# A state space branch with two batches' doublings staggered, and row tiles loaded ahead of the parameter steps

## The diff under test

In the first stage the loads of tiles 0 and 1 and of the norm's scales are issued before those of the decay's parameters. VectorE does the variance and the root of tile 0 inside the rotary angles, and the decay's angles and powers have become generators that are advanced a step or a few after parts of tiles 1 to 11. The transpose of the parameters on TensorE is one group after tile 0, on another PSUM bank. GpSimd issues the weights of the queries, keys and values after tile 0 has landed, those of u after the second tile, and builds its tables from tile 11 on, three steps for each tile in place of two.

In the second stage a pass does levels 0 to 3 of batch p and levels 4 to 6 of batch p-1 in turns, with the outputs of batch p-2 between them, so there are 18 passes in place of 17. The order of the filter tables is changed to fit, u has four buffers in place of three, and the doubling's semaphore is one for each of the two PSUM banks. The work of a batch is the same, and so is the number of units.

```diff
@@ -120,26 +120,25 @@
 def a_sp(k, t):
     sp = k.sp
-    k.d_ident.up(sp.dma_start(out=k.ident_f[:], in_=k.cident), 16)
-    k.d_pos.up(sp.dma_start(out=t.pos_i[:], in_=k.pos.rearrange("o (k j) -> (o k) j", j=32)), 16)
-    k.d_pos.up(sp.dma_start(out=t.invf[:], in_=k.cinv), 16)
-    for d in range(2):
-        for ri, src in enumerate((k.lam_re, k.lam_im)):
-            for hlf in range(2):
-                k.d_par.up(sp.dma_start(out=t.lt[:, d, ri, hlf * 64:(hlf + 1) * 64], in_=src[d]), 16)
-    k.d_par.up(sp.dma_start(out=t.dtt[:].rearrange("p d g -> p (d g)"), in_=k.log_dt.rearrange("(o d) g -> o (d g)", o=1).partition_broadcast(128)), 16)
     def load(i):
         if i >= 4:
             sp.wait_ge(k.q_hb.s, i - 3)
             sp.wait_ge(k.a_sq.s, i - 3)
         k.d_x[i % 4].up(sp.dma_start(out=t.xt[i % 4][:, :], in_=k.x_v[i]), 16)
+    k.d_pos.up(sp.dma_start(out=t.pos_i[:], in_=k.pos.rearrange("o (k j) -> (o k) j", j=32)), 16)
+    k.d_pos.up(sp.dma_start(out=t.invf[:], in_=k.cinv), 16)
     load(0)
+    k.d_g.up(sp.dma_start(out=k.gpre[:], in_=col_view(k.pre_norm), allow_slow_non_contiguous=True), 16)
     load(1)
-    k.d_g.up(sp.dma_start(out=k.gpre[:], in_=col_view(k.pre_norm), allow_slow_non_contiguous=True), 16)
     k.d_g.up(sp.dma_start(out=t.g3[:, 0:2], in_=col_view(k.q_norm), allow_slow_non_contiguous=True), 16)
     k.d_g.up(sp.dma_start(out=t.g3[:, 2:3], in_=col_view(k.kv_norm), allow_slow_non_contiguous=True), 16)
+    k.d_par.up(sp.dma_start(out=t.dtt[:].rearrange("p d g -> p (d g)"), in_=k.log_dt.rearrange("(o d) g -> o (d g)", o=1).partition_broadcast(128)), 16)
+    for d in range(2):
+        for ri, src in enumerate((k.lam_re, k.lam_im)):
+            for hlf in range(2):
+                k.d_par.up(sp.dma_start(out=t.lt[:, d, ri, hlf * 64:(hlf + 1) * 64], in_=src[d]), 16)
+    k.d_ident.up(sp.dma_start(out=k.ident_f[:], in_=k.cident), 16)
     load(2)
     load(3)
     for i in range(4, NT + 11):
...
     k.d_wq.up(pool.dma_start(out=t.wv[:].rearrange("p (h c) -> p h c", c=64), in_=kvv[:, :, 64:128]), 16)
-    k.d_wu.up(pool.dma_start(out=t.wa[:, :, 0:512], in_=k.w_in_v[:, :, O_U:O_U + 512]), 16)
-    for i in range(2):
-        k.q_ms.up(pool.memset(t.lats[i][:, 384:448], 0.0))
-        k.q_ms.up(pool.memset(t.Vst[i][:, :, :, 64:65], 1.0))
 def a_pool(k, t):
...
     for i in range(NT):
         hb(i)
-        if i >= 2:
-            next(pw, None)
-            next(pw, None)
+        if i == 1:
+            k.d_wu.up(pool.dma_start(out=t.wa[:, :, 0:512], in_=k.w_in_v[:, :, O_U:O_U + 512]), 16)
+        if i >= 11:
+            for _ in range(3):
+                next(pw, None)
     for _ in pw:
         pass
     pool.wait_ge(S.s, S.n)
-def a_dve_tables(k, t):
+def a_dve_tables(k, t, var, root_x):
     v, S, at = k.dve, k.v_set, k.at
...
         S.up(cp(out=ki, in_=tmp))
@@ -270,12 +272,21 @@
         S.up(cp(out=tmp, in_=ki))
         S.up(ts(out=dst, in0=src, scalar1=shift, scalar2=None, op0=ALU.add))
         own()
+        if meanwhile is not None:
+            meanwhile(0)
         S.up(stt(out=dst, in0=tmp, scalar=-C1, in1=dst, op0=ALU.mult, op1=ALU.add))
         own()
         S.up(stt(out=dst, in0=tmp, scalar=-C2, in1=dst, op0=ALU.mult, op1=ALU.add))
         own()
         S.up(ts(out=dst, in0=dst, scalar1=-math.pi, scalar2=math.pi, op0=ALU.max, op1=ALU.min))
+    lo, hi = slice(0, 64), slice(64, 128)
+    for T1, T2, e0, s2 in ((k.P1, k.P2, {0: 31, 1: 0}, 1.0), (k.Q1, k.Q2, {0: 0, 1: 32}, -1.0)):
+        for d in range(2):
+            S.up(v.memset(T1[lo, d, e0[d]], 1.0))
+            S.up(v.memset(T1[hi, d, e0[d]], 0.0))
+            S.up(v.memset(T2[lo, d, e0[d]], 0.0))
+            S.up(v.memset(T2[hi, d, e0[d]], s2))
     v.wait_ge(k.d_pos.s, 32)
     S.up(cp(out=t.pos_f[:], in_=t.pos_i[:]))
     own()
...
@@ -283,75 +294,94 @@
     own()
     reduce_turn(t.as_, t.ang, t.at_, t.ai, 0.0)
     at["rsin"] = S.n
-    reduce_turn(t.ac, t.ang, t.at_, t.ai, math.pi / 2)
+    var(0)
+    reduce_turn(t.ac, t.ang, t.at_, t.ai, math.pi / 2, root_x)
     at["rcos"] = S.n
-def a_dve_params(k, t):
+def a_dve_angles(k, t):
     v, S, at = k.dve, k.v_set, k.at
     tt, ts, cp, stt = v.tensor_tensor, v.tensor_scalar, v.tensor_copy, v.scalar_tensor_tensor
-    def own():
-        v.wait_ge(S.s, S.n)
-    for d in range(2):
-        for ri, dst in enumerate((t.lr, t.li)):
-            v.wait_ge(k.p_lam.s, 2 * d + ri + 1)
-            k.v_lam.up(cp(out=dst[:, d, :], in_=k.PS[2][:, 0:32]))
...
+    k.v_lam.up(cp(out=t.lr[:], in_=lam[:, :, 0]))
+    k.v_lam.up(cp(out=t.li[:], in_=lam[:, :, 1]))
+    yield
     v.wait_ge(k.a_dt.s, 1)
-    v.wait_ge(k.v_lam.s, 4)
+    v.wait_ge(k.v_lam.s, 2)
     S.up(tt(out=t.tA[:], in0=t.lr[:], in1=t.dtt[:], op=ALU.mult))
     at["lamdt"] = S.n
     S.up(tt(out=t.tE[:], in0=t.li[:], in1=t.dtt[:], op=ALU.mult))
...
@@ -386,7 +416,6 @@
 def a_dve(k, t):
     v = k.dve
     tt, ts, cp = v.tensor_tensor, v.tensor_scalar, v.tensor_copy
-    a_dve_tables(k, t)
...
-    a_dve_params(k, t)
-    var(0)
-    root_x(0)
+    a_dve_tables(k, t, var, root_x)
     var(1)
-    root_x(1)
     v.wait_ge(k.d_g.s, 48)
     hT(0)
     var(2)
+    root_x(1)
     v.wait_ge(k.a_rope.s, 4)
+    angles, powers = a_dve_angles(k, t), a_dve_powers(k, t)
+    def more(i):
+        if 1 <= i < 5:
+            next(angles, None)
+        elif i >= 6:
+            next(powers, None)
...
@@ -450,6 +486,8 @@
             if j % 4 == 0 and b >= 2:
                 v.wait_ge(k.d_krs[b % 2].s, 16 * (b // 2))
             k.v_kr.up(cp(out=t.krT[b % 2][64:96, cs], in_=t.PLT[64:96, 384:512]))
+        if i < 12:
+            more(i)
         if i + 2 < NT:
             root_x(i + 2)
         if i + 1 < NT:
...
@@ -503,7 +543,14 @@
             k.v_u.up(cp(out=t.ust[bu % 2][:, i % 4, :], in_=k.PS[1][:, :]))
         if i + 3 < NT:
             var(i + 3)
+        if i == 4:
+            for _ in angles:
+                pass
+        elif i < 12:
+            more(i)
         if i == NT:
+            for _ in powers:
+                pass
             matrices()
     for ct in range(4):
         v.wait_ge(k.p_ct.s, ct + 1)
...
+    sq(0)
+    root_x(0)
+    sq(1)
     a.wait_ge(k.v_set.s, k.at["rsin"])
     k.a_rope.up(a.activation(out=t.ss[:, :, 0:16], in_=t.as_, func=AF.Sin))
     k.a_rope.up(a.activation(out=t.ss[:, :, 16:32], in_=t.as_, func=AF.Sin, scale=-1.0))
     a.wait_ge(k.v_set.s, k.at["rcos"])
     k.a_rope.up(a.activation(out=t.cc[:, :, 0:16], in_=t.ac, func=AF.Sin))
     k.a_rope.up(a.activation(out=t.cc[:, :, 16:32], in_=t.ac, func=AF.Sin))
-    a.wait_ge(k.v_set.s, k.at["lamdt"])
-    k.a_dt.up(a.activation(out=t.dec[:], in_=t.tA[:], func=AF.Exp))
-    for n in range(2):
-        dst = (t.sn, t.cs_)[n]
-        a.wait_ge(k.v_set.s, k.at["lamsin%d" % n])
-        k.a_sc.up(a.activation(out=dst[:], in_=dst[:], func=AF.Sin))
-    for i in range(3):
-        sq(i)
-        if i < 2:
-            root_x(i)
+    root_x(1)
+    sq(2)
     for i in range(NI + 1):
+        if i == 1:
+            a.wait_ge(k.d_par.s, k.d_par.n)
+            k.a_dt.up(a.activation(out=t.dtt[:], in_=t.dtt[:], func=AF.Exp))
+        if i == 5:
+            a.wait_ge(k.v_set.s, k.at["lamdt"])
+            k.a_dt.up(a.activation(out=t.dec[:], in_=t.tA[:], func=AF.Exp))
+            for n in range(2):
+                dst = (t.sn, t.cs_)[n]
+                a.wait_ge(k.v_set.s, k.at["lamsin%d" % n])
+                k.a_sc.up(a.activation(out=dst[:], in_=dst[:], func=AF.Sin))
         if i + 2 < NT:
             root_x(i + 2)
...
@@ -652,13 +695,20 @@
             pe.wait_ge(k.v_hT.s, i + 1)
             if i == 0:
                 pe.wait_ge(k.d_wa.s, 16)
-                pe.wait_ge(k.v_lam.s, 4)
             for kk in range(8):
                 inst = pe.matmul(PS[2][:, 0:416], lhsT=t.hT[b % 3][:, kk, (i % 4) * 128:(i % 4 + 1) * 128], rhs=t.wa[:, kk, 512:928], start=(kk == 0), stop=(kk == 7))
             k.p_lat.up(inst)
         if i + 1 < NT:
             xT(i + 1)
+        if i == 0:
...
@@ -796,27 +848,44 @@
-    g = [("g", 0, 0, 3), ("g", 0, 1, 3), ("f", 0, 0, 3), ("k", 0, 0, 3), ("e", 0, 0, 4)]
-    for b in range(NB):
-        nxt, prv = b + 1 < NB, b >= 1
-        for lv in range(7):
-            g += [("l", b, lv, 2)]
-            if lv < 2 and nxt:
-                g += [("g", b + 1, lv, 3)]
-            if lv in (2, 3) and prv:
-                g += [("y", b - 1, lv - 2, 4)]
-            if lv == 4 and nxt:
-                g += [("f", b + 1, 0, 3)]
-            if lv == 5 and nxt:
-                g += [("k", b + 1, 0, 3)]
-            if lv == 6 and nxt:
-                g += [("e", b + 1, 0, 4)]
+    g = [("g", 0, 0, 3), ("g", 0, 1, 3)]
+    for p in range(NB + 1):
+        a, b, nxt, prv = p < NB, p >= 1, p + 1 < NB, p >= 2
+        if b:
+            g += [("l", p - 1, 3, 2)]
+        if a:
+            g += [("e", p, 0, 4)]
+        if nxt:
+            g += [("g", p + 1, 0, 3)]
+        if a:
```

(212 more changed lines are left out.)

111 lines of the change are left out of this document (43 added, 68 removed).

## What the kernel has to compute

```python
h = rms_norm(x, pre_norm)
u_ssm, z_ssm, c_q, c_kv, k_rope, z_mla, q_mem, z_mem, gate_logits = split(h @ w_in)
# state space branch: 32 groups, 16 channels, 64 complex states, two directions
a = exp((lam_re + i * lam_im) * exp(log_dt))          # the decay of each state
s = scan(s[t] = a * s[t-1] + bb @ u[t]);  y = d * u + re(c @ s), summed over directions
y_ssm = gelu(y) * sigmoid(gelu(y) @ glu_w + glu_b)
y_mla = softmax(q @ k.T * 96**-0.5) @ v               # 8 heads, q and k of 64+32, v of 64
y_mem = softmax(q_mem @ k_mem.T * 128**-0.5) @ v_mem  # 4 heads, 256 memory rows
merged = sum(sigmoid(gates[b]) * ((silu(z_b) * y_b) @ w_branch[b]) for b in range(3))
out = x + rms_norm(merged @ w_out, post_norm)
```

## The kernel as it stood

| | |
|---|---|
| median of 3 executions | 2323.61 us (2322.81 to 2407.72) |
| the profiled execution, its own time | 2341.31 us |
| its span, the slowest core | 2339.0 us |
| spans of the eight cores | 2295.5 to 2339.0 us |
| TensorE busy | 2057.1 us (88%) |
| ScalarE busy | 1554.6 us (66%) |
| VectorE busy | 1094.9 us (47%) |
| GpSimd busy | 716.9 us (31%) |
| first stage, roughly | 0 to 350 us |
| second stage, roughly | 350 to 950 us |

### One profiled run, no edit

The page is one execution under the profiler, slowest core; times in us unless marked ns, Lnnn a source line. Parts: engine busy times, 40 slices in busy tenths (PEclk is TensorE's granted clock), DMA queues, the critical chain, the costliest instruction groups (busy, mean ns, idle before and its releaser), DMA issues.

```text
span 2339.0 us, 53339 instructions; the slowest of 8 cores (2295.5 to 2339.0 us)
## 1 busy us (share of the span) xinstructions
PE 2057.1 (88%) x17768; PEld 1131.7 (48%) x17768; DVE 1094.9 (47%) x1746; ACT 1554.6 (66%) x2148; POOL 716.9 (31%) x590
## 2 busy tenths in 40 slices
PE   1788866787878788899999999999999999999997
PEld 0444433454555455455555555555555554444443
DVE  4677756888888772131231133123113313434343
ACT  2556527786788798787787787788777875323232
POOL 2666515565666541001201110120111012131313
PEclk9778778998999899999999999999999999999999
DMA  6497545656766573843453363355336334444433
GB/s 111 121 162 204 129 124 121 111 101 105 131 114 112 108 129 87 245 144 99 134 162 99 109 190 96 95 146 151 98 108 188 98 95 133 120 149 127 139 111 102
DMA packets 241716, 298.69 MB, mean 128 GB/s; under 512 B 129136, under 2 KB 169200, under 8 KB 234736
## 3 DMA queue, kind: packets, MB, share of 16 engines
q1 hardware_dynamic: 186224, 257.54, 40.9%
q0 software_dynamic: 55232, 37.75, 9.8%
HBM read 260.28 MB, written 64.82 MB: 139 GB/s over the span
## 4 chain that ended last, share of the span: by engine, by line
PE 52%; DMA 2%; DVE 2%; issue 1%; POOL 1%; SPq 1%; ACT 0%; DVEq 0%; POOLq 0%; ACTq 0%
PE psp L1865 22%; PE psp L1409 11%; PE psp L1905 7%; PE psp L1423 6%; PE psp L1914 4%; DMA att<-Qd 2%; PE psp L1871 1%; DVE actT L1698 1%; PE psp L1877 1%; DVE ygm L1696 1%; PE psp L1898 1%; POOL mergedT L1767 0%; DMA out<-ot 0%; SPq L1551 0%; DVE mtb L1713 0%
## 5 line engine op out<-in xcount | busy, mean ns | idle before, releaser
L1375 ACT ACTIVATE att<-psp 128x1024 bf16<-128x1024 f32 x1024 | 1040.3, 1026 | 313.1 <-PE psp L1409 302.6
L1865 PE MATMUL psp<-hTc,wr 128*128 128x512 bf16 x2560 | 663.1, 380 | 8.7 <-DVE actT L1693 4.7
L1409 PE MATMUL psp<-att 96*128 96x512 bf16 x2048 | 628.8, 388 | 40.2 <-DMA att<-Qd 19.8
L1423 PEld LDWEIGHTS psp<-att 128*128 128x128 bf16 x8192 | 384.3, 99 | 181.3 <-issue 28.7
L1423 PE MATMUL psp<-att 128*128 128x65 bf16 x8192 | 427.3, 196 | 5.1 <-ACT Oraw L1383 4.2
L1865 PEld LDWEIGHTS psp<-hTc,wr 128*128 128x128 bf16 x2560 | 247.4, 97 | 306.7 <-issue 14.3
L1762 POOL TENSOR_TENSOR mt<-mt,mtb 128x512 f32<-128x512 f32 x64 | 81.1, 1267 | 838.3 <-DVE mtb L1713 838.3
L1713 DVE SCALAR_TENSOR_TENSOR mtb<-th,psp 128x512 f32<-128x512 bf16 x128 | 88.0, 688 | 360.2 <-PE psp L1905 338.9
L1630 ACT ACTIVATE th<-psp,bgh 128x512 bf16<-128x512 f32 x192 | 131.4, 684 | 139.2 <-PE psp L1865 139.2
L1905 PE MATMUL psp<-actT,wbr 128*128 128x512 bf16 x768 | 210.4, 378 | 4.9 <-DVE actT L1698 4.9
L988 DVE TENSOR_TENSOR e<-psp,spw 128x1024 bf16<-128x1024 f32 x112 | 136.5, 1219 | 63.6 <-PE psp L1225 39.0
(11 more groups left out here) (266 smaller groups left out, 2598.8 us busy)
## 6 DMA issues: line engine op xcount, KB each, us to landing
wr<-wsc SPq DMA_DIRECT2D x320, 256.0 KB, 2.8
att<-Vd SPq DMA_DIRECT2D x64, 520.0 KB, 6.0
att<-Kd SPq DMA_DIRECT2D x64, 512.0 KB, 5.3
xr<-x SPq DMA_DIRECT2D x32, 512.0 KB, 4.8
out<-ot POOLq DMA_DIRECT2D x32, 512.0 KB, 6.2
xt<-x SPq DMA_DIRECT2D x24, 512.0 KB, 6.2
wsc<-w_in POOLq DMA_DIRECT2D x40, 256.0 KB, 7.8
hTd<-att SPq DMA_DIRECT2D x8, 1024.0 KB, 5.2
```

What stands on the lines that cost most here:

```text
L1375: k.a_exp.up(k.act.activation(out=k.ta.PT[n % 3], in_=k.PSP[n % 2][:, :], func=AF.Exp, scale=QSCALE))
L1409: inst = pe.matmul(k.PS[2 * (n % 2) + i], lhsT=t.KT[qi % 2][0:96, kt * 128:(kt + 1) * 128], rhs=t.QT[qi % 2][0:96, :], start=True, stop=True)
L1423: inst = pe.matmul(k.PS[4][:, j * 65:(j + 1) * 65], lhsT=t.PT[n % 3][:, i * 512 + j * 128:i * 512 + (j + 1) * 128], rhs=t.VA[qi % 2][:, 2 ...
L1865: inst = pe.matmul(out, lhsT=t.wr[w % W_RING][:, kk, :], rhs=hT[:, kk, :], start=(kk == 0), stop=(kk == 7))
```

## Forecast, written ahead of the run

VectorE was taken to bound the second stage, at 93% busy. 2324 us less 20 for the start and 42 for the state space branch gave 2262 us, 8 times in 10 between 2225 and 2302 us.

## Timing with the edit

Run time went down by 1.6%.

The change is faster by 1.6%: the ratio of its runs to those of the kernel before is 0.984, with a 95% interval of 0.9803 to 0.9877. Two of its four executions took 2281.53 and 2283.28 us, against 2315.94 to 2323.61 us before. In the other two, of 2370.24 and 2499.27 us, the cores of one die ran longer at a lower granted clock (0.85 to 0.92, where the other die had 0.97), so they and executions like them are left out of every ratio and comparison here, and the plain median of the four, 2326.76 us, shows no gain.

A forecast was written before the change was run, and what follows sets the result against it.

The forecast's parts named there:

- the start: Parameter steps ahead of the row tiles: 28 us gained, 8 us charged for steps moved between tiles, net 20 us.
- the state space branch: Second stage, beside the attention: no engine is full, covering waits in the doubling saves 42 us.
- The tile at the front: Start of the first stage: loading the tile first moves the first transpose from 47.82 to near 20 us, 28 us gained.
- What returns between the tiles: First stage: about 20 us of removed VectorE steps return between tiles, where VectorE has room; 8 us charged.
- The hand-over of the levels: Doubling: a second batch's level covers waits, in 410 us TensorE's 45.0 before matmuls, VectorE's 27.6 before levels.
- VectorE as the bound: Second stage, 400 to 880 us: VectorE at 93% busy takes 427 us for its 397.5 us, 53 less.
- discount from 53 to 42 us: Second stage: gain counted as 42 us, as the extra lead batch lengthens the end and GpSimd's products stay in the way.
- The last stage: The stage after the attention and state space branch: claimed unchanged.
- The way to the other side: Both stretches: VectorE queues behind other work, waits grow, the start's 20 us vanish; about 2372 us; slower by over 2% 0.04.

The follow-up runs named there:

- second stage alone: First-stage code of the kernel before, with the rest taken from the change; ratio 0.9874 to the kernel before.
- first stage alone: The change's code up to the end of the first stage, with the rest from the kernel before; ratio 0.9945 to the kernel before.

## Afterwards

### Why the prediction was right in its direction, and where its sizes were off

Forecast were 2262 us and a gain of 62 us: 20 from the start and 42 from the state space branch. Measured is a ratio of 0.984 to the time before, which is 37 us of 2323, and executions of 2282 us. That lies in the range given, 2225 to 2302 us, but a gain within 2% had only a chance of 0.30, where one over 2% had 0.66. The direction held, and so did both places of the gain; both sizes were too large, and what was said to bound the second didn't bound it. The main cause of the gain is the staggering of two batches' levels. With the change's second stage alone the kernel ran at a ratio of 0.9874, which is 29 us, and with its first stage alone at 0.9945, which is 13 us; with all of the change but the levels of a batch in a row again, at their old places, the second stage took 594.9 us in place of 560.1 (589.9 before), and the gain of that stage was gone. Stage times and starts are medians of the eight cores in the profiled execution, where no core is named.

**The tile at the front.** The prediction put the first transpose near 20 us. It starts at 16.0 us, from 48.2 before: 32 us in place of 28.

**What returns between the tiles.** The prediction moved some 20 us of VectorE's parameter steps between the tiles and charged 8 us for them. (On core 0 of the kernel before VectorE is busy for 16.6 us in 20.4 to 42.3 us, where they stand.) The first stage alone brought 13 us of the 32, so 19 us came back. The step that failed is this term, in its size and in its cause: most of it is one wait near the start. On core 0 the scaling of tile 0 is 32.1 us earlier (at 12.27 us, before at 44.34), that of tile 2 only 19.7 us (30.85 and 50.53), that of the last tile 13.1 us (268.35 and 281.50). So 12 of the 19 us are gone by tile 2. Tile 2's load stands behind the parameters' loads in SyncE's queue, VectorE needs tile 2 before it finishes tile 1, and the second transpose comes at 30.19 us. With that load issued earlier, tile 1 was scaled 6.4 us sooner and the first stage ended 5.4 us sooner, so the load is about half of the 12 us. The parameter steps themselves hardly show: they stand in tiles 1 to 11, and at tile 10 the lead is still 21.1 us (96.95 and 118.04). It shrinks from there on, where GpSimd builds three steps of its tables for each tile in place of two. No run gave GpSimd two again, so that this is the cause is not shown. The 4 us by which the first transpose came sooner than forecast hide part of the 11 us that this term was short.

**The hand-over of the levels.** The prediction read the waits between VectorE and TensorE in the doubling as time that a second batch's level can cover. It can. TensorE's waits for a level in 400 to 760 us of core 0 fell from 33.6 to 1.2 us, and VectorE's fell from 24.5 to 10.2 us.

**VectorE as the bound.** The prediction counted VectorE's idle time down to 93% busy. It missed: in the second stage of the change VectorE is at 335.92 of 400 us, 84%, as its first 400 us on core 0 show (stretch, length, busy us of PE, PEld, DVE, ACT, POOL, granted clock, DMA share, GB/s):

```profile
328.00:728.00 400.00, 327.62 (x3940) 212.07 (x3940) 335.92 (x252) 331.61 (x380) 263.23 (x135) 0.95 0.72 119
```

In 360 us at the same place, from 400 to 760 us, it was busy for 303.5 us before and 306.4 us after. What held the pace was in large part a wait at the outputs: TensorE waited 29.9 us in that stretch for VectorE to read an output, where it had waited 11.8 us before. They leave through one PSUM bank, so the second output's matmuls can't start before VectorE has read the first. VectorE has two other things to do first. Its timeline on core 0, and TensorE's:

```profile
618.42 1.21 DVE L1066 TENSOR_TENSOR e<-psp,spw 128x1024 bf16<-128x1024 f32 x1
619.56 1.21 DVE L1058 TENSOR_TENSOR GB<-tw 128x1024 bf16<-128x1024 f32 x1
620.69 1.21 DVE L1078 SCALAR_TENSOR_TENSOR yg<-gw,yv 128x1024 bf16<-128x1024 f32 x1
621.83 0.73 DVE L1071 SCALAR_TENSOR_TENSOR yv<-U,dcol,psp 128x512 f32<-128x512 bf16 x1
```

```profile
618.05 0.22 PE L1337 MATMUL psp<-Sb,CA 128*128 128x127 bf16 x1
...
619.46 0.59 PE L1491 MATMUL psp<-att 96*128 96x512 bf16 x2
622.71 1.76 PE L1329 MATMUL psp<-U,W 128*128 128x512 bf16 x6 [2.65 <-DVE yv L1071]
624.26 0.65 PE L1505 MATMUL psp<-att 128*128 128x65 bf16 x8
...
631.88 0.41 PE L1505 MATMUL psp<-att 128*128 128x65 bf16 x8
```

The first output's last matmul starts at 618.05 us. VectorE works through a level, a table sum (619.56) and the doubled output of an older batch (620.69) and reads the output at 621.83 us. TensorE waits 2.65 us until 622.71 us, with the attention's scores behind it in the same queue. With the reading moved ahead of the table sum and the doubled output the second stage took 531.2 us, TensorE's wait fell from 29.9 to 6.6 us, and VectorE reached 91% in the stage's first 400 us (362.53 us). So it was not VectorE's amount of work that kept this stage to 30 us where 42 were forecast, but to a large part the order of VectorE's queue, and putting that right gave 29 us more. The kernel before has the same two instructions ahead of that reading. The forecast's discount from 53 to 42 us, for the extra lead batch and GpSimd's products, was worked out from no row, and no run shows either.

The Trainium skill, page "Perfetto Trace Analysis", section "Optimizing Tensor Performance", says that independent matmul groups should rotate through different PSUM banks so that emptying one overlaps the next group's matmuls. The trace agrees from the other side: with one bank for both outputs TensorE waited 29.9 us in 360 us after the change. No run here gave the outputs a second bank, as attention and levels hold the other seven.

**The last stage.** It was forecast unchanged, and it is: 1386.5 us before and 1384.2 us after.

**The way to the other side.** The prediction named fixed orders that make VectorE queue behind other work. It did not decide the sign, but it took part of the gain. In a kernel that had the levels of a batch in a row at the change's places on TensorE, and where VectorE so read an output one level later, it was real: its second stage took 645.7 us, 56 us more than before.

### What to carry to other kernels

Where two engines pass a chain back and forth and neither is full, independent work of a second chain between the hand-overs pays, here 30 us of 590, and 35 us against the same arrangement without it. After such a change read the waits again and look at what an in-order queue does ahead of the instruction that frees a shared buffer; moving two instructions behind it was worth 29 us here, about as much as the staggering. When a load or a step is put ahead of others at the start, follow the second and third tile too, since a queue's order can make tile 1 wait for tile 2.

### What the runs showed of the hardware

A short wait of TensorE can cost more than its length. The granted clock (the third number from the end; columns as in the row of 328 to 728 us above) around the wait of 2.65 us above, on core 0:

```profile
619.00:622.00 3.00, 1.05 (x14) 0.54 (x11) 3.00 (x4) 2.22 (x3) 1.09 (x1) 0.97 1.16 182
622.00:625.00 3.00, 2.29 (x15) 1.44 (x16) 1.70 (x2) 0.00 (x0) 1.84 (x1) 0.50 1.16 140
625.00:628.00 3.00, 3.00 (x23) 2.04 (x22) 1.07 (x3) 1.02 (x1) 0.00 (x0) 0.50 1.09 238
...
631.00:634.00 3.00, 2.40 (x36) 1.70 (x32) 2.00 (x3) 3.00 (x5) 2.34 (x1) 1.00 0.33 83
```

TensorE stands idle from 620.05 to 622.71 us. From 0.97 in the first row the clock falls to 0.50, which is 1.2 of 2.4 GHz, in all of the second, and it is back at 1.00 in the last row. In between the same eight 65-column matmuls take 0.65 us in place of 0.41 (the rows at 624.26 and 631.88 us of TensorE's timeline above). Over 400 to 760 us the clock is 0.93 before, 0.96 with the change and 0.99 where the output is read early, so part of each gain is clock. How large a part was not measured by itself. The Trainium skill's page "TensorE: Matmul & The Clock Gate", in "Part 1: The HAM clock gate", says that a gate halves the array's clock after the engine has been idle; the trace agrees, with 0.50 from 622 us on, in the course of the wait of 2.65 us.

VectorE's instructions also differ in length with what else runs. Two sums of tables in SBUF on core 0 of the kernel before, and what GpSimd did beside the second (beside the first it did nothing):

```profile
406.97 1.23 DVE L980 TENSOR_TENSOR GB<-tw 128x1024 bf16<-128x1024 f32 x1 [0.24 <-DVE tw L969]
...
433.73 3.15 POOL L949 TENSOR_TENSOR gw<-gw,yv 128x1024 f32<-128x1024 f32 x1
...
434.90 3.05 DVE L980 TENSOR_TENSOR GB<-tw 128x1024 bf16<-128x1024 f32 x1 [0.24 <-DVE tw L969]
```

All sums of this shape there took from 1215 to 3056 ns, while a level's product, which reads PSUM and a power, stayed at 1210 to 1226 ns. The Trainium skill's page "SBUF — State Buffer", in "Who interferes with whom", says that a VectorE instruction with two inputs in SBUF contends with GpSimd's reads and one with a single such input does not; both ranges and the rows agree with it. In the second stage of core 0 VectorE was busy for 430.6 us before and 418.4 us after with the same 332 instructions, 12 us less, which could come from how its sums fall against GpSimd's products. That was not isolated.
